# Delta rule of the next token tile interleaved with a tile's ConvFFN and pooling mixer

**Profile.** How to read it: one execution, slowest core, us unless ns; L and a number is a source line. 1 busy time by engine, 2 the same in 40 slices (tenths; PEclk the granted TensorE clock), 3 DMA queues, 4 the chain that set the end, 5 groups by cost and what they waited for, 6 DMA issues and landing times.

```text
span 2628.3 us, 43329 instructions; the slowest of 8 cores (2607.2 to 2628.3 us)
## 1 busy us (share of the span) xinstructions
PE 1923.1 (73%) x14445; PEld 1278.5 (49%) x14445; DVE 1531.3 (58%) x2998; ACT 1068.0 (41%) x2044; POOL 913.5 (35%) x957
## 2 busy tenths in 40 slices
PE   5866789649949567699639977956521699818996
PEld 4655556336635456355315544545420366504664
DVE  5857577368338577486258526857511488147852
ACT  3635455027126467164116413546400166004631
POOL 3254133344214342143254314343432233173321
PEclk8957889769969788799859987978755799958998
DMA  6320166236545210355225525321175555505552
GB/s 123 66 65 17 33 113 115 47 64 113 89 116 102 66 34 2 72 91 100 44 48 97 95 63 133 65 75 34 38 92 162 115 87 80 100 0 97 90 96 70
DMA packets 115792, 204.40 MB, mean 78 GB/s; under 512 B 22530, under 2 KB 91282, under 8 KB 103057
## 3 DMA queue, kind: packets, MB, share of 16 engines
q0 software_dynamic: 38384, 141.40, 32.1%
q1 hardware_dynamic: 77192, 60.23, 8.0%
HBM read 321.83 MB, written 21.18 MB: 131 GB/s over the span
## 4 chain that ended last, share of the span: by engine, by line
PE 64%; DMA 8%; POOL 8%; DVE 8%; issue 6%; ACT 5%; SPq 0%; DVEq 0%; ACTq 0%; POOLq 0%
PE pb L1404 26%; PE pb L1419 12%; PE pb L792 8%; POOL arena L1536 4%; DMA o_srec<-arena 3%; PE pb L986 3%; PE pb L1317 3%; POOL arena L690 2%; PE pb L971 2%; DMA arena<-w_up 2%; PE pb L1411 2%; ACT arena L1079 1%; PE pb L713 1%; DVE arena L1168 1%; PE pb L1711 1%
## 5 line engine op out<-in xcount | busy, mean ns | idle before, releaser
L1777 DVE SCALAR_TENSOR_TENSOR arena<-pb,vecs_sb,arena 128x384 f32<-128x384 f32 (+1 forms) x1488 | 764.9, 569 | 157.4 <-ACT arena L1448 123.1
L1404 PE MATMUL pb<-arena 128*128 128x386 bf16 (+1 forms) x4224 | 672.9, 322 | 24.1 <-DMA arena<-w_up 24.1
L1404 PEld LDWEIGHTS pb<-arena 128*128 128x128 bf16 x4224 | 411.6, 98 | 282.3 <-issue 38.6
L1448 ACT ACTIVATE arena<-pb,vecs_sb 128x384 f32<-128x384 f32 (+1 forms) x528 | 345.4, 656 | 251.0 <-PE pb L1404 240.9
L1375 POOL TENSOR_TENSOR arena<-arena 128x384 bf16<-128x384 f32 (+1 forms) x264 | 253.8, 961 | 468.4 <-ACT arena L1440 355.0
L1419 PE MATMUL pb<-arena 128*128 128x384 bf16 (+1 forms) x2112 | 327.8, 318 | 0.0
L698 ACT ACTIVATE arena<-xT 128x384 bf16<-128x384 f32 (+1 forms) x120 | 50.7, 493 | 605.5 <-DVE xT L1486 318.0
L1079 ACT ACTIVATE arena<-pb 128x512 bf16<-128x512 f32 (+1 forms) x463 | 233.1, 607 | 144.1 <-PE pb L1040 50.2
L1419 PEld LDWEIGHTS pb<-arena 128*128 128x128 bf16 x2112 | 206.5, 98 | 120.3 <-issue 0.4
L792 PE MATMUL pb<-arena 128*128 128x387 bf16 (+3 forms) x1536 | 255.4, 330 | 12.9 <-DMA arena<-w_in 12.9
L792 PEld LDWEIGHTS pb<-arena 128*128 128x128 bf16 x1536 | 152.7, 100 | 113.6 <-issue 25.0
(11 more groups left out here) (191 smaller groups left out, 2210.6 us busy)
## 6 DMA issues: line engine op xcount, KB each, us to landing
arena<-w_up POOLq DMA_DIRECT2D x66, 1024.0 KB, 9.1
arena<-w_down POOLq DMA_DIRECT2D x48, 704.0 KB, 6.6
arena<-w_in POOLq DMA_DIRECT2D x24, 1024.0 KB, 9.0
arena<-scr SPq DMA_DIRECT2D x34, 512.0 KB, 5.5
arena<-st_rec SPq DMA_DIRECT2D x16, 512.0 KB, 4.9
o_srec<-arena SPq DMA_DIRECT2D x16, 512.0 KB, 6.0
arena<-xp SPq DMA_DIRECT2D x14, 512.0 KB
yp<-arena SPq DMA_DIRECT2D x14, 512.0 KB, 2.7
```

The costliest lines, as they stand in the source:

```text
L1404: ins = pe.e.matmul(pb[:, 0:t.n + 2], lhsT=w[:, ab, kc, (i % 2) * 128:(i % 2 + 1) * 128], rhs=b["xn"][:, kc, t.c0:t.c0 + t.n + 2], start=( ...
L1448: act.e.activation(out=b["t0"][c % 6][:, 0:t.n], in_=R.of(k, sg, "up", idx, ab)[:, 2:2 + t.n], func=AF.Identity, bias=self.vcol(fcb, fc), ...
L1777: i = dve.e.scalar_tensor_tensor(out=out[:, off:off + m], in0=pb[:, off + tap:off + tap + m], scalar=w, in1=out[:, off:off + m], op0=ALU.m ...
```

**Starting point.**

| | us |
|---|---|
| median of 3 runs | 2635.39 (2633.03 to 2717.58) |
| profiled execution | 2630.05 |
| its span on the core shown | 2628.3 (cores 2607.2 to 2628.3) |
| TensorE busy, matmuls / weight loads | 1923.1 (73%) / 1278.5 (49%) |
| VectorE busy | 1531.3 (58%) |
| ScalarE busy | 1068.0 (41%) |
| GpSimd busy | 913.5 (35%) |
| HBM read / written | 321.83 MB / 21.18 MB |

**Reference program.**

```python
def conv_ffn(h, prev, w_up, conv_w, conv_b, w_down):
    u = jnp.einsum('bld,df->blf', h, w_up)
    uc, buf = causal_dwconv(prev, u, conv_w)          # width 3
    uc = uc + conv_b.astype(uc.dtype)
    a, b = uc[..., :D_FF], uc[..., D_FF:]
    return jnp.einsum('blf,fd->bld', jax.nn.silu(a) * b, w_down), buf

def gdn_mixer(...):
    proj = jnp.einsum('bld,de->ble', h, w_in)         # q, k, v, z, beta, decay
    qkv_c, conv_new = causal_dwconv(conv_prev, qkv, conv_w)   # width 4, then silu, l2norm of q and k
    o, S = gated_delta_rule(q, k, v, g, beta, S0, chunk)      # chunked: T = (I + lower)^-1 per chunk and head,
                                                              # S carried from chunk to chunk
    o = o * lax.rsqrt(jnp.mean(o * o, axis=-1, keepdims=True) + EPS) * norm_w.astype(jnp.float32)
    o = o * jax.nn.silu(z.astype(jnp.float32)).reshape(B, L, GDN_HEADS, GDN_DV)
    out = jnp.einsum('ble,ed->bld', o.reshape(B, L, GDN_VAL).astype(h.dtype), w_out)

def trunk(...):
    for i in range(DEPTH):                            # DEPTH = 2: layer 0 gdn_mixer, layer 1 pool_mixer
        x = x + mixer(rmsnorm(x, norm_mix[i]))        # pool_mixer: windows 2/4/8/16, mean minus token, 4 group maps
        x = x + conv_ffn(rmsnorm(x, norm_ffn[i]))
    y = rmsnorm(x, norm_final)
```

**Patch.** Six token tiles of 272, 384 (four times) and 384 tokens (256 of the prompt and 128 samples) take the place of the three super tiles. A tile's ConvFFN 0, pooling mixer and ConvFFN 1 form a "main" list of items, and the delta rule of the next tile a "side" list of steps; each engine's program weaves the side steps between the main items in the same proportions (`weave`). Output projection of tile k, final transposes of tile k-1, load and input projection of tile k+1 stand in front of each woven stretch. Tile 0's delta rule and tile 5's main list have nothing beside them. Within a tile's delta rule one chunk's inverse runs at a time, with the state steps of the chunk before it between its steps. PSUM is split in rings: in a woven stretch the up-projection has 4 banks and the side list 4. The weights are converted once to bf16 in HBM by DMA and then read per tile in 97 pieces of up to 512 KB, by DMAs of the SP queue, eight buffers deep. The row factor of the heads' norm is one power on GpSimd in place of a logarithm and an exponential on ScalarE.

```diff
+R_PRE, R_P, R_UP, R_DN, R_ALONE = (0, 1, 4, 5, 6, 7), (0, 1, 2, 3, 4, 5, 6, 7), (0, 1, 2, 3), (0, 1, 2), (0, 1, 2, 4, 5, 6, 7)
+R_NMF, R_NML, R_A, R_B, R_SB = (3,), (2,), (4, 5), (6, 7), (4, 5, 6, 7)
...
-SUPER = [ST(656, 0, 328, False), ST(768, 656, 384, False), ST(640, 1424, 384, True)]
...
+TILES = [ST(272, 0, False), ST(384, 272, False), ST(384, 656, False), ST(384, 1040, False), ST(384, 1424, False), ST(256, 1808, True)]
...
-NA, NCB, NSS = 2, 3, 3
+NCB = 2
...
+DN = [(0, 0), (1, 0), (0, 1), (1, 1)] + [(dc, half) for dc in range(2, 8) for half in range(2)]
...
+def weave(main, side, total, steps, lead):
+
+    done = seen = 0
+    for weight in main:
+        seen += weight
+        want = min(steps, max(0, seen - lead) * steps // (total - lead))
+        while done < want:
+            next(side)
+            done += 1
+    assert seen == total
+    for _ in side:
+        done += 1
 
...
+    LEAD = 100
+
+    def woven(self, k, main, side):
+
+        weave(main, side, self.MAIN_SLOTS, len(self.sched[k + 1]) if k + 1 < NTL else 0, self.LEAD)
+
     def tensor(self, e):
         pe, S = Eng(e), self.S
         pe.wait_ge(S["cst"], 1)
         pe.wait_ge(S["iniP"], "ones")
         pe.wait_ge(S["iniD"], "idb")
-        for k, st in enumerate(SUPER):
-            self.pe_load(pe, k, st)
-            self.pe_proj(pe, k, st)
-            self.pe_chunk(pe, k, st)
-            self.pe_out(pe, k, st)
-            self.pe_ffn(pe, k, st, 0)
-            self.pe_pool(pe, k, st)
-            self.pe_ffn(pe, k, st, 1)
-            self.pe_final(pe, k, st)
+        self.pe_load(pe, 0)
+        for dc in range(8):
+            self.pe_nm(pe, 0, "P", dc)
+        self.pe_proj(pe, 0)
+        for _ in self.pe_chunk(pe, 0):
+            pass
+        for k in range(NTL):
+            self.pe_out(pe, k, 0, 4)
+            if k:
+                self.pe_final(pe, k - 1)
+            if k + 1 < NTL:
+                self.pe_load(pe, k + 1)
+            for a in (4, 6):
+                self.pe_out(pe, k, a, a + 2)
+                if k + 1 < NTL:
+                    for dc in range(2 * a - 8, 2 * a - 4):
+                        self.pe_nm(pe, k + 1, "P", dc)
+            if k + 1 < NTL:
+                self.pe_proj(pe, k + 1)
+            else:
+                for dc in range(8):
+                    self.pe_nm(pe, k, "F0", dc)
+            self.woven(k, self.pe_main(pe, k), self.pe_chunk(pe, k + 1))
+        self.pe_final(pe, NTL - 1)
...
+    def pool_convert(self, pool, g):
+        a, z = CONV[g]
+        for p in range(a, z):
+            src = self.wts[p].rearrange("p (a f) -> (p a) f", f=2048)
+            dst = self.w16[p].rearrange("p (a f) -> (p a) f", f=2048)
+            pool.e.dma_start(out=dst, in_=src).then_inc(*self.S["cw%d" % g].mark(p))
...
+    def sp_weight(self, sp, n):
+        S = self.S
...
+        sp.wait_ge(S["cw%d" % g], CONV[g][1] - 1)
+        self.piece_wait(sp, n - NW)
+        c = 1408 if stage[0] == "D" else 2048
+        sp.e.dma_start(out=self.WS[:, n % NW, 0:c], in_=self.w16[p, :, 0:c]).then_inc(*S["wl%d" % (n % NW)].mark(n))
...
-                act.wait_ge(S["cdve"], k, "B", j, "ms")
-                act.e.activation(out=v["rs"][0:L, :], in_=v["ss"][0:L, :], func=AF.Ln).then_inc(*mark(k, "B", j, "lno"))
-                act.wait_ge(S["cact"], k, "B", j, "lno")
-                act.e.activation(out=v["rs"][0:L, :], in_=v["rs"][0:L, :], func=AF.Exp, scale=-0.5).then_inc(*mark(k, "B", j, "rs"))
...
+    W_UP, W_DN, W_TAIL, W_MIX = 13, 18, 25, 25
+    MAIN_SLOTS = 2 * (44 * W_UP + 16 * W_DN + 2 * W_TAIL) + 10 * W_MIX
+
+    def ring_up(self, k):
+        return R_ALONE if TILES[k].last else R_UP
+
+    def ring_dn(self, k):
+        return R_ALONE if TILES[k].last else R_DN
...
+    def pe_main(self, pe, k):
+        yield from self.pe_up(pe, k, 0)
+        yield from self.pe_down(pe, k, 0)
+        yield from self.pe_mix(pe, k)
+        yield from self.pe_up(pe, k, 1)
+        yield from self.pe_down(pe, k, 1)
...
+            pb = self.ring.take(pe, self.ring_up(k), (k, sg, "up", s), S["cv"], k, sg, s, 0)
...
+            elif name == "rs":
+                pool.wait_ge(S["cdve"], k, "B", j, "ms")
+                tt(out=v["rso"][0:L, :], in0=v["ss"][0:L, :], in1=self.mhalf[0:L, :], op=ALU.pow).then_inc(*mark(k, j, "rs"))
```

More of the change, by code:

```diff
@@ L13 @@
 D = 1024
-NH = 8
 DFF = 2816
@@ L78 @@
 SEMS = {
-    "tr": "a group of transposes stands in PSUM", "nm": "a norm's sum of squares stands in PSUM",
+    "tr": "a group of transposes stands in PSUM", "nm": "a block's squares are in a norm's sum",
     "up": "a projection tile stands in PSUM", "zpe": "a step of the decay factors stands in PSUM", "dn": "a residual tile stands in PSUM",
-    "so": "rows of a new convolution state stand in PSUM",
+    "dh": "the first half of a down-projection's sum is in PSUM", "so": "rows of a new convolution state stand in PSUM",
@@ L83 @@
     "cpe": "a group of a chunk step stands in PSUM",
[L85 to L96, removed]
-}
@@ new lines @@
+    "za": "a ScalarE step of the decay factors", "cact": "a ScalarE step of a chunk",
+    "evD": "VectorE has read a transposed group out of PSUM", "xn": "a normed block", "cv": "a tap of a convolution",
+    "x": "a residual block is updated", "zd": "a VectorE step of the decay factors", "pl": "a pooled block", "cdve": "a VectorE step of a chunk", "iniD": "constants",
+    "xh": "the right edge of a normed tile is kept",
+    "sqP": "GpSimd's squares of a block", "sqh": "the squares of head blocks", "hal": "the left edge of a normed tile", "edge": "a step of the sample states' share of a convolution",
@@ L102 @@
+    "h": "a gated tile", "tl": "a tail is kept", "win": "a step of the window sums", "cpool": "a GpSimd step of a chunk", "iniP": "constants",
+}
+NW = 8
+NSS = 6
+DMA_SEMS = (["cst", "ldx0", "ldx1", "ldst", "wba", "ldf0", "ldf1", "stst", "prec", "msk", "row", "rows", "sty0", "sty1"]
+            + ["wl%d" % i for i in range(NW)] + ["wp%d" % i for i in range(NW)] + ["cw%d" % i for i in range(8)] + ["rec16"]
+            + ["rec%d" % i for i in range(NSS)] + ["srec%d" % i for i in range(NSS)])
 VEC_COLS = {}
@@ L158, in build_vecs, with __init__ @@
     return v
[L161 to L166, removed]
 class ST:
-    def __init__(self, nP, pos0, width, last):
-        self.nP, self.pos0, self.last, self.hasS = nP, pos0, last, last
+    def __init__(self, nP, pos0, last):
+        self.nP, self.pos0, self.last = nP, pos0, last
         self.first = pos0 == 0
@@ new lines, in chunk_schedule @@
+def chunk_schedule(jobs):
+    lev = lambda j: 16 if jobs[j][2] == 16 else (8 if jobs[j][0] == "S" else 128)
+    out = [("A", 0, "rows"), ("A", 0, "prep")]
+    n = len(jobs)
+    for j in range(n):
+        own = a_steps(lev(j))
+        mine = []
+        for s in own:
+            mine.append(("A", j, s))
+            if s == "kk1" and j + 1 < n:
+                mine.append(("A", j + 1, "rows"))
+            if s == "b20" and j + 1 < n:
+                mine.append(("A", j + 1, "prep"))
+        before = [("B", j - 1, s) for s in B_P] if j else []
+        lead, done = 6, 0
+        for i, s in enumerate(mine):
+            out.append(s)
+            while before and done < len(before) and i >= lead + done * max(1, (len(mine) - lead - 2) // len(before)):
+                out.append(before[done])
+                done += 1
+        out += before[done:]
+    return out + [("B", n - 1, s) for s in (B_S if jobs[-1][0] == "S" else B_P)]
@@ L343, in __init__ @@
         self.o_spool = dout("o_spool", [240, D]); self.o_sffn = dout("o_sffn", [2, 32, 5632])
+        self.order = weight_order()
+        self.place = {key: n for n, key in enumerate(self.order)}
     def sb(self, name, shape, dt):
@@ new lines, in layout @@
+        r_qkvz = self.region(32 * TW * 2)
+        r_small = self.region(4 * 3 * 64 + 8 * 3 * 32 + 1024 + 1024)
+        r_a = self.region(22528)
+        r_c = [self.region(12288) for _ in range(NCB)]
+        r_b = self.region(4096 + 64)
+        r_h = self.region(22 * TW * 2)
+        r_t = self.region(6 * TW * 4)
+        r_s = self.region(3 * TW * 4)
+        A, b = self.A, {}
+        self.b = b
+        self.within(r_qkvz)
+        b["QKVZ"] = A([128, 32, TW], BF16)
+        self.within(r_small)
@@ new lines, in layout @@
+        for nm in ("u", "ax", "sp", "lnqk"):
+            b[nm] = A([128, 3, 16], F32)
+        for nm in ("g", "Gs", "bneg", "fd", "eG", "rinv", "gt", "epsq"):
+            b[nm] = A([128, 3, 8], F32)
+        b["rows"] = A([24, 2, 128], F32)
+        b["gx"] = A([128, 16, 8], F32)
+        self.within(r_a)
+        for nm in ("X", "eGr"):
+            b[nm] = A([128, 1024], F32)
+        at = self.aoff
+        b["Xs"] = A([128, 1024], F32)
+        self.aoff = at
+        b["Ta"] = A([128, 1024], BF16); b["Tb"] = A([128, 1024], BF16)
@@ new lines, in layout @@
+        b["M0"] = b["Y"] = A([128, 1024], BF16)
+        for nm in ("LI", "Ba", "Bb", "Kw"):
```

(230 more changed lines are left out.)

2484 lines of the change are left out of this document (1154 added, 1330 removed).

**Estimate beforehand.** TensorE was taken to bound the ConvFFNs, with nothing full in the delta rule; five rounds of 1850 us less 60, a 220 us start and a 340 us end sum to 2350 us, range 2180 to 2540.

**Outcome.** The edit cost 15.4% of the run time.

The changed kernel takes 3039.79 us (3036.63 to 3213.08 over 9 runs) against 2634.94 us before (10 runs): the ratio is 1.154, with a 95% interval of 1.153 to 1.156. It is 15% slower. The forecast was 2350 us, 2180 to 2540.

A forecast was written before the change was run, and what follows sets the result against it.

The forecast's parts named there:

- an exposed start of 220 us: Before the rounds: load and projection (80 us) and tile 0's two and a bit chunks, one inverse at a time (140).
- five rounds of 370 us: Per 384-token tile: 285 us woven and about 85 us unwoven; five such rounds are 1850 us.
- less 60 for the narrow first tile: Deduction of 60 us from the five rounds' 1850 us because tile 0 is narrow.
- 340 us for tile 5 alone: At the end: tile 5's main list with its sample states and the last store, about 340 us.
- the one on the weights: Software queue converts 51 MB in 300 us at 168 GB/s, perhaps holding up tile 0 by some 30 us.
- The slow outcome that the forecast named: In-order lists wait, weights come late: woven stretch 360 us, not 285; about 2720 us; chance of slower 0.11.
- 285 was forecast: Woven stretch of a 384-token tile: 250 us of TensorE, 222 us of VectorE close behind, estimated at 285 us.
- 85 was: Unwoven part of a round: projection (38 us), output projection, load, norms and final transposes, about 85 us.
- The gain forecast from the weave: Idle times of delta rule and pooling mixer go under the ConvFFNs' matmuls; nearly all of it lies on the path.
- the 35 allowed: TensorE idle time in a woven stretch: 250 us of TensorE work in an estimated 285 us.
- the streamed loads: 97 weight pieces read six times, about 300 MB at 286 GB/s, some 1050 us of DMA, hidden.

**Why the prediction was wrong.**

What was forecast: 2350 us, the sum of an exposed start of 220 us, five rounds of 370 us less 60 for the narrow first tile, and 340 us for tile 5 alone. What was measured: 3040 us, 15% slower than before. By the profile of the changed kernel (3050 us) the 700 us between them are: start 674 for 220 (+454), round 0 337 for 310 (+27), rounds 1 to 3 399, 396 and 392 for 370 (+77 together), round 4 497 for 370 (+127), tile 5 355 for 340 (+15).

The step that failed is the one on the weights. It said that converting 51 MB takes 300 us and "may hold up tile 0 by some 30 us". It priced the conversion as bandwidth and asked when the converted pieces were wanted. The main cause of the slowdown is what the conversion does to others: 97 DMAs from HBM to HBM are handed out in a burst at the start, each with a 32 KB packet that holds an engine for 4.7 us, and the engine takes packets from this queue and from the other one in turn, so that every second packet of the other queue waits 4.7 us. On that other queue 24 KB of decay rows, which the delta rule writes to HBM and reads back before its first inverse, stood behind seven weight pieces and a token tile and had been written at 346 us; their first read, 64 KB in 74 packets on each engine, nearly all of 64 B, took another 185 us. It landed at 532 us, and nearly nothing of tile 0's delta rule can start without it (TensorE was busy for 0.5 of 416 us). That is the hole, and not the end of the conversion, whose last packet passed at 563 us. With only eight of the 97 pieces converted and every load reading one of these eight (so the same bytes, but wrong values), the kernel took 2616.8 us: 423 us less, and 0.6% less than before the change. With the conversions handed out one at a time until the end of tile 0's round it took 2819 us. With the same bytes converted in short packets (1 KB or less, 43 ns in the mean) the first read landed in 20 us instead of 185, with the engines just as full, so it is the length of a packet and not the fill of the engines that holds the small ones; the time did not fall (3129 us), as GpSimd then waited 459 us to issue them. The conversion was also mis-sized as bandwidth: it took 485 us for 51 MB, 105 GB/s, where the forecast took 168 GB/s from the casting loads into SBUF of the kernel before and had 300 us.

The slow outcome that the forecast named, woven stretches of 360 us from in-order lists that wait for each other and weights that come late, is not what cost the 405 us: in rounds 1 and 2 a woven stretch took 304 and 297 us where 285 was forecast, its unwoven part 95 to 99 where 85 was. Only in round 4 is it as long (2310 to 2695 us, 385 us), which is the third term below.

The gain forecast from the weave was too large even so: with eight pieces converted the kernel stands at 2617, not 2350. Three terms. First, the exposed start is still 257 us, not 220. Second, the round: 370 us was forecast for the 409 that 384 tokens took before, (1603 - 785) / 2, and it came to 393 to 396, so most of that gain is gone. The delta rule and pooling mixer of before had more TensorE work in them than idle time (134 of 200 us in the first delta rule, 16 of 66 in the first mixer), and that work moves along: a round of before had 316 us of TensorE; the round after has 315 us of it in 399. Idle time per round fell from 93 to 84 us only. The woven stretch idles 63 us of 304, more than the 35 allowed. The gaps over 1 us add up to 59: 13.3 and 7.5 us at the side list's start, where in-order TensorE waits for the decay rows' round trip through HBM and its sequel with the whole main list behind it, 5.4 at the head, five gaps of 1.6 to 6.0 us in the mixer, and the like. And undoing the weave alone cost 68 us a round, so it does hide work, but of a delta rule that now runs one inverse at a time. With eight pieces converted tile 0's alone took 135 us (122.7 to 257.4 us) for one chunk of 16 and two of 128 tokens, where before one of 16 and five of 128 took 200: at most 67 us for a chunk in place of 40, by my estimate 60 to 80 us more for the three chunks of a round. By that estimate most of what the weave hides is what this arrangement had added; no run separates the two. Third, round 4, whose delta rule holds the sample states: the sum gave it 370 us like the others and named the states only beside tile 5's main list. It is 101 us longer than the three before it, and 104 us longer with eight pieces converted. One piece of this is again GpSimd's issuing. Before the last of the 16 casting loads of the states it stood 38 us, and TensorE 35 us behind it:

```profile
2584.17 0.88 POOL L2003 DMA_DIRECT2D arena<-st_rec  x1 [38.05 <-issue]
2588.22 2.73 PE L1231 MATMUL pb<-U,WS 128*128 128x386 bf16 x8 [35.23 <-DVE arena L976]
```

With eight pieces converted this wait was 40.1 us, and the kernel before has one of 22.3 us at the same load. What the rest of the 101 us is made of was not taken apart.

After a gap TensorE also comes back at half its clock. The chain of waits around the 13.3 us gap of round 1, the up-projection's groups of eight 386-column matmuls:

```profile
1141.57 2.57 PE pb L1231 x8
1144.57 2.43 PE pb L1231 x8
1147.22 2.65 PE pb L1231 x16
1150.32 1.33 PE pb L1231 x8
```

The granted clock right behind the gap and from 1150 us on is the third number from the right:

```profile
1141.00:1147.00 6.00, 6.00 (x27) 3.34 (x28) 4.87 (x9) 1.50 (x3) 4.31 (x3) 0.52 0.27 72
1150.00:1158.00 8.00, 8.00 (x70) 5.30 (x68) 7.28 (x15) 5.16 (x9) 4.92 (x4) 1.00 0.77 238
```

Eight matmuls take 2.57 us right behind the gap, at a granted clock of 0.52, and 1.33 us some 8 us later, at 1.00; for 8 x 386 columns that is close to 1.2 and 2.4 GHz. The woven stretch has a granted clock of 0.90 where the pure up-projection of before had 0.98, so its 241 us of TensorE are up to 9% more than the same columns at that clock would take.

What was right: the streamed loads (325.55 MB with all else on that queue, median 3.8 us for 512 KB) hide outside the conversion, as TensorE waits only 2.6 us for one of them after 674 us, and tile 5 alone costs about what was said, 355 us and 337 with eight pieces converted for 340. TensorE is the busiest engine of a woven stretch, but for 241 of 304 us and not near full. The power on GpSimd took 18 instructions of 1.65 us; what the exchange is worth was not measured.

**What to carry to other kernels.**

A background transfer is priced by what stands behind it, not by its bytes: ask which small transfer on another queue is needed next, how long one packet of the bulk stream holds an engine, and how many packets that transfer and what is ahead of it on its own queue have. A mean packet size hides this where packets of two kinds are mixed: look at the counts by size. Hand bulk work out after the transfers that a chain waits for; handing it out in small doses alone gave back 221 of 423 us here. And before weaving two stages, compare the idle time that each has with the TensorE work that moves along; a stage that is two thirds TensorE frees a third, and in-order lists give part of that back.

**What the runs showed of the hardware.**

- With long packets on one side, two DMA queues share the engines packet by packet, not by bytes: 800 packets (half of them 32 KB, half a few bytes) against 800 of 64 B in 120 us, 1244 against 1185 in 187 us, 255 against 255 in 40 us with the conversions handed out one by one. In the last the other queue moved 23 GB/s of weights (0.91 MB in 40 us). With conversion packets of 1 KB and less the counts were 7462 against 1177 in 20 us.
- A casting DMA of 512 KB from HBM to HBM formed one packet of 32 KB on each of the 16 engines when source and destination were contiguous, which took 4.7 us, and packets of 1 KB when read in rows of 512 elements. All 97 took 485 us in the first form (105 GB/s of bf16) and 574 us in the second (89 GB/s).
- GpSimd stalls on issuing short-packet DMAs: 459 us in all for 97 conversions, up to 39 us at once, in the burst; 349 us with the same DMAs handed out one by one; 38 us before the last of 16 state loads, whose packets have some 250 B (16640 packets and 4.20 MB on that queue after 674 us). With 32 KB packets it issued 50 DMAs in 24 us. That outstanding packets are what it waits for was not tested.
